# A decoder layer on eight cores: residual placed in PSUM ahead of each norm's last products, with a rearranged start

## The diff under test

- The residual. For the first norm, TensorE opens a bank with a bf16 identity matmul ("own", start=True), VectorE overwrites it with ALPHA * y for the second half of the columns, and the output products of that half accumulate on top (start=False). The statistics and the first normalising pass read and write PSUM. For the second norm, `ypart` puts ALPHA * y + the down products so far into two banks opened in the same way, and the two 256-column pieces of "end" accumulate on them.
- Banks. The last V tile takes the bank of the V tile two before it; gate and up products alternate between two banks (before: three).
- The turn behind the first norm. The second part of x1 is transposed between the high products of the first two chunks of "gu" 0, whose low products come behind; ScalarE's table for Silu is loaded behind the square root of the first norm. 42 fillers during the norm (before: 56).
- The start. 66 fillers (before: 44) on a tile that VectorE sets to 1, without the wait for GpSimd's constants. The halves of x for k < 3 lie contiguous in HBM. For the first half of k = 0, and for k >= 3 in both halves, all products on high parts of x run ahead of the ones on low parts.

```diff
-WARM_START, WARM_LN, WARM_TURNS = 44, 56, (10, 0, 0, 0)
+WARM_START, WARM_LN, WARM_TURNS = 66, 42, (10, 0, 0, 0)
+            if kind == 2 and t == 6:
+                s.append(("own",))
-O_BANKS = [b for b in range(3) if b != BANK["v", 2, ST - 1]]
+LAST_V_BANK, SUM_BANK = BANK["v", 2, ST - 3], BANK["v", 2, ST - 4]
+BANK["v", 2, ST - 1] = LAST_V_BANK
+O_BANKS = [BANK["v", 2, ST - 2], SUM_BANK]
...
+        def gu_bank(g):
+            return PV_BANK if g % 2 else LAST_V_BANK
...
-                    return xt[a[0], :, a[1] * HALF:(a[1] + 1) * HALF] if a[1:] else xt[a[0]]
+                    return xh[a[0], a[1]] if a[1:] else xt[a[0] - X_HALVED]
...
         ScalarE
                     act.activation(std[:, 0:1], mv[:, 1:2], ACT.Sqrt, bias=eps_t[:, 0:1]).then_inc(ln_std, 1)
+                    if n == 0:
+                        act.activation(table_t[:, :], eps_t[:, :], ACT.Silu)
...
-                    if part == 2:
-                        act.activation(table_t[:, :], eps_t[:, :], ACT.Silu)
...
         VectorE
+            dve.memset(warm_t[:, :], 1.0).then_inc(warm_ready, 1)
-            def added(cols, bank):
-                dve.scalar_tensor_tensor(out=y[:, cols], in0=y[:, cols], scalar=ALPHA, in1=bank, op0=ALU.mult,
+            def added(cols, bank, into):
+                dve.scalar_tensor_tensor(out=into, in0=y[:, cols], scalar=ALPHA, in1=bank, op0=ALU.mult,
                                          op1=ALU.add).then_inc(y_added, 1)
...
-                dve.scalar_tensor_tensor(out=y[:, cols], in0=y[:, cols], scalar=mv[:, 0:1], in1=g,
+                dve.scalar_tensor_tensor(out=sums, in0=sums, scalar=mv[:, 0:1], in1=g,
                                          op0=ALU.subtract, op1=ALU.mult).then_inc(y_centred, 1)
...
-                dve.scalar_tensor_tensor(out=y[:, cols], in0=y[:, cols], scalar=std[:, 1:2], in1=b,
+                dve.scalar_tensor_tensor(out=shaped(y[:, cols]), in0=sums, scalar=std[:, 1:2], in1=b,
                                          op0=ALU.mult, op1=ALU.add).then_inc(ln_done, 1)
...
+                elif what == "own":
+                    dve.wait_ge(own_loaded, 16)
+                    dve.wait_ge(sum_opened, 1)
+                    dve.tensor_scalar(ps[:, SUM_BANK, :], y[:, HALF:D], ALPHA, None, ALU.mult).then_inc(own_put, 1)
                 elif what == "ln1":
-                    sums(O_BANKS, [DONE["o", KC - 2], DONE["o", KC - 1]])
+                    dve.wait_ge(rows_loaded[0], 32)
+                    dve.wait_ge(done, DONE["o", KC - 2])
+                    added(slice(0, HALF), ps[:, O_BANKS[0], :], ps[:, O_BANKS[0], :])
+                    dve.wait_ge(y_added, 1)
+                    dve.bn_stats(stats[:, 0, :], ps[:, O_BANKS[0], :])
+                    dve.wait_ge(done, DONE["o", KC - 1])
+                    chain(dve.bn_stats(stats[:, 1, :], ps[:, SUM_BANK, :]))
+                    dve.bn_aggr(mv[:, :], stats[:, 0:2, :]).then_inc(ln_stats, 1)
...
                 elif what == "ypart":
-                    added(slice(HALF, D), ps[:, Y_BANK + 1, :])
+                    dve.wait_ge(sum_opened, 3)
+                    for quarter in range(2):
+                        cols = slice(quarter * GW, (quarter + 1) * GW)
+                        added(slice(HALF + quarter * GW, HALF + (quarter + 1) * GW), ps[:, Y_BANK + 1, cols],
+                              ps[:, O_BANKS[quarter], 0:GW])
...
                     for quarter in range(2):
                         dve.wait_ge(done, DONE["end", 1 + quarter])
-                        dve.tensor_tensor(y[:, cols], y[:, cols], ps[:, 2 * quarter, 0:GW], ALU.add)\
-                           .then_inc(y_added, 1)
-                        dve.wait_ge(y_added, 5 + quarter)
-                        op = dve.bn_stats(stats[:, 1 + quarter, :], y[:, cols])
+                        op = dve.bn_stats(stats[:, 1 + quarter, :], ps[:, O_BANKS[quarter], 0:GW])
...
         TensorE
+            def x1_piece(part):
+                pe.wait_ge(ln_done, part + 1)
+                for j in range(2):
+                    k = 2 * part + j
+                    op = pe.transpose(ps[:, X1_BANK + part, j * P:(j + 1) * P], y[:, k * P:(k + 1) * P], ident[:, :])
+                op.then_inc(x1_turned, 1)
+                keep_warm(WARM_TURNS[part], PV_BANK)
+                if part % 2:
+                    opened(ps[:, O_BANKS[part // 2], 0:GW])
+            def opened(sums):
+                n = sums.shape[-1] // P
+                pe.matmul(sums, ident_bf[:, :], ident_bf[:, :].unsqueeze(1).broadcast_to([P, n, P]), start=True,
+                          stop=False).then_inc(sum_opened, 1)
...
-            pe.wait_ge(consts_ready, 6)
-            keep_warm(WARM_START, Z_BANK)
+            pe.wait_ge(warm_ready, 1)
+            keep_warm(WARM_START, Z_BANK, warm_t)
+            pe.wait_ge(consts_ready, 6)
...
+                    for low in range(2) if k >= X_HALVED else ():
+                        if low:
+                            split_ready(INDEX["x", k])
+                        else:
+                            pe.wait_ge(hi_ready, INDEX["x", k] + 1)
+                        for half in range(2):
+                            cols = slice(half * HALF, (half + 1) * HALF)
+                            for pr in range(2):
+                                w = chunk(weight("ks", k // 2), k % 2 * 2 + pr)
+                                for part in (0,) if low else (0, 1):
+                                    op = pe.matmul(ps[:, BANK["k", pr, half], :], w[part], x_t[:, k, low, cols],
+                                                   start=False, stop=low == 1 and k == KC - 1)
...
+                elif what == "own":
+                    pe.wait_ge(evac_lo, TASK["v", 2, ST - 4] + 1)
+                    opened(ps[:, SUM_BANK, :])
...
+                    elif st == ("o", 0, 1):
+                        pe.wait_ge(own_put, 1)
...
-                                         chunk(weight("wo", m), nh, HALF), m == 0, m == KC - 1)
+                                         chunk(weight("wo", m), nh, HALF), m == nh == 0, m == KC - 1)
...
-                    elif part == 0 and g >= 3:
-                        pe.wait_ge(h_done, g - 2)
+                    elif part == 0 and g >= 2:
+                        pe.wait_ge(h_done, g - 1)
+                    if g == part == 0:
                         pe.wait_ge(x1_hi, 1)
+                        for k, w in chunks:
+                            pe.matmul(ps[:, gu_bank(0), :], act_hi[:, k, :], w[0], start=k == 0, stop=False)
+                            pe.matmul(ps[:, gu_bank(0), :], act_hi[:, k, :], w[1], start=False, stop=False)
+                            if k == 0:
+                                x1_piece(1)
                         pe.wait_ge(x1_lo, 1)
+                        for k, w in chunks:
+                            op = pe.matmul(ps[:, gu_bank(0), :], act_lo[:, k, :], w[0], start=False, stop=False)
```

More of the change, by code:

```diff
@@ L281, in plan @@
         if at >= 0 and u[:2] != ("wv", 0):
-            while steps[min(at + 1, len(steps) - 1)][0] in ("evac", "qrow", "silu", "mix", "mixsplit", "scan", "convsplit", "cum", "norm"):
+            while steps[min(at + 1, len(steps) - 1)][0] in ("evac", "qrow", "silu", "mix", "mixsplit", "scan", "convsplit", "cum", "norm", "own"):
                 at += 1
@@ L402, in layer @@
         ident_bf = sb(persistent, "ident_bf", [P, P], BF16)
+        warm_t = sb(persistent, "warm_t", [P, P], BF16)
         masks = sb(persistent, "masks", [P, 2, P], BF16)
@@ L492, in layer @@
         bias_ready = sem("bias_ready")
+        warm_ready = sem("warm_ready")
         q_rowed, q_turned, q_hi_done = sem("q_rowed"), sem("q_turned"), sem("q_hi_done")
@@ L507, in layer @@
         ht_turned, ht_hi_done, ht_lo_done = sem("ht_turned"), sem("ht_hi_done"), sem("ht_lo_done")
+        sum_opened, own_put = sem("sum_opened"), sem("own_put")
         stored, dve_step = sem("stored"), sem("dve_step")
@@ L914, in _ @@
                         act.wait_ge(h_done, g - 1)
-                    act.activation(silu_t[:, g % 2, :], ps[:, g % 3, 0:GW], ACT.Silu).then_inc(silu_done, 1)
+                    act.activation(silu_t[:, g % 2, :], ps[:, gu_bank(g), 0:GW], ACT.Silu).then_inc(silu_done, 1)
                 elif what == "ht":
@@ L941, in add_parts, with normalised, shaped @@
                 dve.tensor_tensor(dst, dst, bank[:, n:2 * n], ALU.add).then_inc(evac_lo, 1)
-            def added(cols, bank):
-                dve.scalar_tensor_tensor(out=y[:, cols], in0=y[:, cols], scalar=ALPHA, in1=bank, op0=ALU.mult,
+            def added(cols, bank, into):
+                dve.scalar_tensor_tensor(out=into, in0=y[:, cols], scalar=ALPHA, in1=bank, op0=ALU.mult,
                                          op1=ALU.add).then_inc(y_added, 1)
[L948 to L963, removed]
+            def normalised(n, cols, sums, first):
+                def shaped(t):
```

(93 more changed lines are left out.)

2 lines of the change are left out of this document (1 added, 1 removed).

## What the kernel has to compute

```python
mixed = concat(stick_breaking_attention, dilated_window_attention,   # 4 heads x 64 each
               forgetting_attention, short_gated_conv)               # 4 heads x 64, 256 channels
x = layer_norm(ALPHA * x + mixed @ w_out, ln1_g, ln1_b)              # ALPHA = 2 ** 0.25
ffn = (silu(x @ w_gate) * (x @ w_up)) @ w_down                       # width 2816
out = layer_norm(ALPHA * x + ffn, ln2_g, ln2_b)
```

## Where the time went without the edit

| | before |
|---|---|
| median of 3 runs | 318.12 us |
| the profiled execution's own time | 317.72 us |
| its span on the slowest core (of 314.7 to 315.9) | 315.9 us |
| granted TensorE clock, mean of the cores | 0.993 to 0.998 |
| TensorE (PE) busy | 305.8 us, 97% |
| VectorE (DVE) busy | 195.7 us, 62% |
| ScalarE (ACT) busy | 189.0 us, 60% |
| GpSimd (POOL) busy | 128.7 us, 41% |
| DMA, mean rate | 202 GB/s |
| chain of waits, share of the span | PE 94%, DMA 3%, DVE 2% |

### Profiler output for the unedited kernel

How to read it: one execution, slowest core, us unless ns; L and a number is a source line. 1 busy time by engine, 2 the same in 40 slices (tenths; PEclk the granted TensorE clock), 3 DMA queues, 4 the chain that set the end, 5 groups by cost and what they waited for, 6 DMA issues and landing times.

```text
span 315.9 us, 5162 instructions; the slowest of 8 cores (314.7 to 315.9 us)
## 1 busy us (share of the span) xinstructions
PE 305.8 (97%) x1890; PEld 267.9 (85%) x1890; DVE 195.7 (62%) x298; ACT 189.0 (60%) x282; POOL 128.7 (41%) x88
## 2 busy tenths in 40 slices
PE   6999999999999999999999999999999999999991
PEld 6778999998899999889889999888888888888881
DVE  2583556443656453225556337576999988888775
ACT  4564866545636823547455647636987777877630
POOL 4866822638567578663603996940000000000000
PEclk9999999999999999999999999999999999999998
DMA  7998850041873651944234698999999999999401
GB/s 170 314 337 263 250 136 3 1 133 35 193 187 115 127 80 35 240 161 138 99 95 169 172 285 251 305 300 325 313 320 324 342 337 352 297 315 350 146 1 66
DMA packets 18770, 63.85 MB, mean 202 GB/s; under 512 B 2480, under 2 KB 2480, under 8 KB 18744
## 3 DMA queue, kind: packets, MB, share of 16 engines
q1 hardware_dynamic: 18744, 63.51, 66.4%
HBM read 62.94 MB, written 0.56 MB: 201 GB/s over the span
## 4 chain that ended last, share of the span: by engine, by line
PE 94%; DMA 3%; DVE 2%; SPq 1%; issue 0%; ACT 0%; DVEq 0%
PE ps L1182 26%; PE ps L1184 25%; PE ps L1183 25%; PE ps L1369 4%; PE ps L1352 3%; DMA x_raw<-xt 3%; PE ps L1204 3%; PE ps L1320 2%; PE ps L1321 2%; PE ps L1226 1%; PE ps L1203 1%; SPq L642 1%; PE ps L1439 1%; DVE y L972 0%; DVE y L966 0%; PE ps L1404 0%
## 5 line engine op out<-in xcount | busy, mean ns | idle before, releaser
L744 POOL TENSOR_TENSOR w_lo<-raw,w_hi 128x1024 fp32r<-128x1024 f32 (+1 forms) x23 | 55.1, 2410 | 29.1 <-ACT w_hi L790 29.1
L1182 PE MATMUL ps<-w_hi,x_t 128*128 128x256 f32 (+1 forms) x216 | 61.3, 284 | 0.0
L1184 PE MATMUL ps<-w_hi,x_t 128*128 128x256 f32 (+1 forms) x216 | 60.7, 281 | 0.0
L1183 PE MATMUL ps<-w_lo,x_t 128*128 128x256 f32 (+1 forms) x216 | 60.5, 280 | 0.0
L1182 PEld LDWEIGHTS ps<-w_hi,x_t 128*128 128x128 f32 x216 | 40.8, 189 | 0.2
L1183 PEld LDWEIGHTS ps<-w_lo,x_t 128*128 128x128 f32 x216 | 40.8, 189 | 0.2
L1184 PEld LDWEIGHTS ps<-w_hi,x_t 128*128 128x128 f32 x216 | 40.7, 188 | 0.0
L1182 PE MATMUL ps<-x_t,w_hi 128*128 128x512 f32 x96 | 39.4, 411 | 0.7 <-DVE x_t L982 0.7
L1184 PE MATMUL ps<-x_t,w_lo 128*128 128x512 f32 x96 | 37.8, 394 | 0.0
L1183 PE MATMUL ps<-x_t,w_hi 128*128 128x512 f32 x96 | 37.7, 393 | 0.0
L790 ACT ACTIVATE w_hi<-raw 128x1024 fp32r<-128x1024 f32 (+1 forms) x30 | 31.1, 1054 | 10.2 <-PE ps L1184 5.7
(11 more groups left out here) (157 smaller groups left out, 713.9 us busy)
## 6 DMA issues: line engine op xcount, KB each, us to landing
raw<-w_gu SPq DMA_DIRECT2D x15, 512.0 KB, 10.7
raw_late<-w_gu SPq DMA_DIRECT2D x11, 512.0 KB, 7.4
raw<-w_feat SPq DMA_DIRECT2D x10, 512.0 KB, 5.3
raw_last<-w_gu SPq DMA_DIRECT2D x9, 512.0 KB, 9.3
raw_more<-w_gu SPq DMA_DIRECT2D x9, 512.0 KB, 13.2
raw<-w_out SPq DMA_DIRECT2D x8, 512.0 KB, 4.0
raw_late<-w_down SPq DMA_DIRECT2D x8, 512.0 KB, 11.4
raw<-w_q SPq DMA_DIRECT2D x6, 512.0 KB, 6.6
```

The source lines that it names most:

```text
L744: pool.tensor_tensor(lo, raw, hi.bitcast(F32), ALU.subtract).then_inc(lo_pool, 1)
L1182: pe.matmul(dst, w[0], v[0], start=first, stop=False)
L1183: pe.matmul(dst, w[0], v[1], start=False, stop=False)
L1184: return pe.matmul(dst, w[1], v[0], start=False, stop=last)
```

## Expected

TensorE, busy for 305.8 of 315.9 us, bounds the kernel, so only its waits can be won. Start -0.5, first norm -0.1, second norm -0.45 and perhaps -0.2: together -1.25 us, 316.9 us, range 315.8 to 318.1.

## Measured

Run time stayed within half a per cent, down by 0.38%.

| | before | after |
|---|---|---|
| median of 6 runs | 318.1 us | 316.79 us |
| the profiled execution's own time | 317.72 us | 316.58 us |
| its span on the slowest core | 315.9 us | 314.8 us |
| ratio of times, with its 95% interval | | 0.9962 (0.995 to 0.9975) |

The forecast was 316.9 us, in 315.8 to 318.1. The median moved by 1.31 us. The ratio stands for 1.2 us (0.0038 x 318); it leaves out the runs in which one die showed a lower granted clock (336.49 and 336.66 us before, 335.62 after), so that it compares 317.55 to 318.12 us with 316.17 to 317.18 us.

The account below looks back on a forecast made before the run.

Parts of the forecast that it names:

- Second norm: Between the last product and the last statistics: the add of 0.42 us goes, -0.45 us.
- normalising out of PSUM: Second norm: four 512-column passes take 0.75 us from SBUF, an add reading PSUM 0.67; perhaps -0.2 us in all.
- First norm, the add: Behind the last product before the first norm: VectorE's add of 0.67 us goes off the path, -0.65 us.
- The openings: Real TensorE work of 512 + 256 + 256 columns, at 59 ns for 128 columns a cost of 0.47 us.
- The early table load: Behind the first norm: moving the Silu table load in front of the first copy of x1 costs perhaps 0.1 us.
- The first norm with its openings: First norm's sum of the add saved, the openings and the moved Silu table load: -0.1 us.
- Start: Kernel's start: high parts first and contiguous halves gain, earlier or longer fillers don't reach the stop for x; sum -0.5 us.
- contiguous halves: Loads of x at the start: 2 KB rows are kept at both ends, given 0.2 us of gain.
- high parts first: At the start: removes TensorE's 0.27 us wait at 16.36 for a low part of x.
- the early fillers: At the start: 66 fillers end by 8.0 us at the latest and don't reach the stop for x at 13.55.
- Two accumulators instead of three: Gate and up products: they wait for a multiplication that ends a whole group earlier, so 0.
- The strongest way to the other side: Copies wait behind the table load, V tile behind its earlier bank, each about 1 us, with 0.47 of openings: 319.0 us.

## Looking back

### Why the prediction was right

The forecast was 316.9 us and 316.79 was measured (ratio 0.9962, 0.995 to 0.9975). The main cause is the place of the residual: with both residuals added again behind the last products, 56 fillers in the first norm again and everything else as changed, the kernel took 317.84 us, 1.05 us more, and its ratio to the kernel before was 0.9996. Its ten runs (317.24 us and more) all lie above the five of the changed kernel that the ratio compares (316.17 to 317.18 us).

- That TensorE is the bound and only its waits can be won was right: it was 97% busy before and after, and the stretches without a wait in them moved only by what was added to them.
- Second norm. The forecast took the 0.42 us add between the last product and the last statistics off the path, -0.45 with its gap. Measured: 4.29 us from the last product's end to the end of VectorE's work before, 3.85 after, -0.44. Right.
- The forecast took perhaps -0.2 us from normalising out of PSUM. That step failed: each 512-column pass still takes 0.75 to 0.76 us. The comparison was of two different forms: the add that took 0.67 us multiplies by a constant, the passes take their scalar from a tile (mean or deviation), and they cost 0.75 wherever their data lie. Whether it is the scalar that makes the difference, no run tests.
- First norm, the add. The forecast was -0.65; the first filler to the first transpose went from 3.14 to 2.36 us, -0.78, of which 0.1 are gaps around the add and its semaphore. Right in mechanism, a little small.
- The openings, priced at 59 ns for each 128 columns and so at 0.47 us. Measured: 0.13 us for the one of 512 columns (end of the K stage to the first filler, 179.17 to 179.30, and 179.16 with the residual behind the products and so without openings), and by the same comparison 0.03 and 0.09 for those of 256 (4.47 against 4.44 us from the first to the fourth transpose, 92.34 against 92.25 behind it), about 0.25 in all. The term was sized too large, by 0.22 us.
- The early table load, priced at 0.1 us. The copy of the first part of x1 starts 0.53 us after its transposes instead of 0.43. Right as far as these rows show; no run puts the load back alone.
- What the forecast left out: the second pair of transposes now stands between products. Before, it ran while TensorE had to wait for the copy of the first part and cost little or nothing. Put back ahead of the first product, with the rest as changed, the first to fourth transposes take 4.29 us instead of 4.47 (4.14 before the change). The move between the products cost 0.18 us. The first norm with its openings nets -0.78 + 0.33 + 0.06 + 0.13 = -0.26, against the -0.1 of the forecast; the cheap openings and the larger gain of the add made up for the missed transposes and more.
- Start, -0.5 in the forecast, -0.44 measured as the median of the cores (K stage ended at 30.03, then 29.59 us). The sum is near, its two terms are not. The 0.2 us for contiguous halves was wrong: with strided halves the time is 316.79 us and the stage ends at 29.59, both unchanged. The 0.27 us for high parts first was read off a row of the weight load, which overlaps the matmuls; that wait cost TensorE 0.11 us (two products 0.34 us apart instead of 0.23). What the stage gained behind k = 2 is 0.17 us, 14.31 to 14.14 as the median. With high parts first alone taken back, the median core ended the stage 0.12 us later, the slowest 0.66 (a wait of 0.94 us for a low part), and the kernel took 317.13 us. The remaining 0.27 us of the 0.44 came ahead of k = 3, where the forecast had put nothing but the layout.
- That the early fillers win nothing at the start is borne out but not settled: with the old fillers alone, on another chip, the stage ended no later (29.36 against 29.70 us). The argument for it was incomplete. It looked at the stop for x; but on all cores of both profiles the first product waited for the last filler, 6.95 us as the median before and 6.45 after.
- Two accumulators instead of three, priced at 0: the fourth transpose to the last product's end moved from 92.28 to 92.34 us, and without the openings it is 92.25. Right.
- The strongest way to the other side was that the copies wait about 1 us behind the table load and the V tile about 1 us behind its earlier bank. The copy waits 0.10 us longer, and the stretch that holds the V tile takes 179.16 us without openings and 179.17 before: neither happened.

So the direction and the main terms were right, but that the total was met within 0.1 us is luck, because misses cancelled: 0.2 us of passes and 0.2 of layout that never came, 0.18 for the transposes and 0.1 too much for high parts first, against 0.22 us of openings that cost less, 0.13 more from the add and 0.27 of the start that no term had.

What stays open: where 0.27 of the 0.44 us of the start come from. Strided halves and old fillers each show no loss alone, high parts first 0.12 us on the median core; with all three taken back the stage ends at 30.21, or 30.02 without the two cores whose first products ran at the low clock level. Where x lands differs from core to core and run to run by as much (29.06 to 30.03 us within the changed kernel), so one profile each can't settle a tenth.

The rule that this change has to obey is one of the Trainium skill, "PSUM — Partial Sum Buffer", section "The four PSUM rules": VectorE's writes to PSUM don't touch the bits by which a matmul decides to add or to overwrite, so a bank that VectorE fills must have been opened by TensorE. No run here leaves the openings out while it keeps the residual in PSUM; the trace shows only their price.

### What to carry to other kernels

A residual that is known early can be put into the accumulator while TensorE is still busy; at the end of a chain product, statistics, normalise this is worth the whole add (0.44 and 0.78 us here) for openings that cost TensorE 0.12 to 0.13 us a norm. When the wait behind a norm gets shorter, look at what ran in it for nothing: transposes moved out of a wait into the stream of products cost 0.18 us. A wait in a row of the weight load is not yet a wait of the matmuls: look at the spacing of the matmul rows (0.27 us against 0.11 here). Compare stretches over all cores: with a spread of a few tenths in the loads, the time of the slowest core mixes the change with the draw of that run.

### What the runs showed of the hardware

- The clock at the start. With the start as before, 44 fillers 0.11 us apart behind GpSimd's constants, and x late by chance, TensorE stood for 0.86 us and its next products started 0.57 and then seven times 0.43 us apart instead of 0.23, costing some 1.7 us. Another core of the die did the same after 0.79 us, and a third, after equally slow fillers and a stop of 0.69 us, ran on at 0.23. The granted clock is recorded as 1.00 for this very stretch, 8.4 to 11.5 us, with 8 matmuls in it where the next 3.1 us hold 15. So the spacing of equal matmuls shows the level where the column doesn't. The Trainium skill, "TensorE: Matmul & The Clock Gate", section "What's actually happening", has the clock follow how busy the engine has been lately, at half or full rate. The two spacings agree with two such rates; the third core shows that the stop alone doesn't decide. In the changed kernel stops of up to 1.04 us (ahead of 8.67 us on core 2) behind products at the high level didn't lower it.
- A table load of ScalarE took 1.28 us, from 210.81; the activation ahead of it had ended at 210.78, and the next started at 212.10, with no further delay. The Trainium skill, "ScalarE: Activation LUTs", section "What ACT_TABLE_LOAD costs", gives about 1283 ns for the load, which the trace confirms, and about 1380 ns of drain with it, which doesn't show between these instructions; here the measurement decides.
- A bf16 matmul among fp32 ones can cost less than its place in the records suggests. The opening of 512 columns is recorded with 0.38 us, and a 512-column fp32 product takes 0.23 us by the spacing of its rows; the opening delayed the stream by less. The mask product, the opening and the next two products, core 1 of the changed kernel:

```profile
187.56 0.23 PE L1386 MATMUL ps<-masks,ident_bf 128*128 128x128 bf16 x1
187.63 0.38 PE L1252 MATMUL ps<-ident_bf 128*128 128x512 bf16 x1
187.66 0.47 PE L1197 MATMUL ps<-w_hi,x_t 128*128 128x256 f32 x1
187.96 0.28 PE L1198 MATMUL ps<-w_lo,x_t 128*128 128x256 f32 x1
```

From the mask to the second product it is 0.40 us with the opening. Before the change, on core 4, the mask stands at 187.96 us, the products at 188.00 and 188.20, so 0.24 us: the opening costs 0.16 here; over the whole stretch from the K stage to the first filler 0.13 us are paid.
